# First expert layer: 16 register-addressed visits and two tiles of four 32-row quarters instead of 16 + 7 visits

**Profiler page.** The page is one execution under the profiler, slowest core; times in us unless marked ns, Lnnn a source line. Parts: engine busy times, 40 slices in busy tenths (PEclk is TensorE's granted clock), DMA queues, the critical chain, the costliest instruction groups (busy, mean ns, idle before and its releaser), DMA issues. The chain is left out here.

```text
span 2949.3 us, 38536 instructions
## 1 busy us (share of the span) xinstructions
PE 2715.0 (92%) x14743; PEld 2118.4 (72%) x14743; DVE 1757.2 (60%) x2731; ACT 1305.7 (44%) x2037; POOL 268.4 (9%) x250
## 2 busy tenths in 40 slices
PE   6999888979999979998799979999899899889998
PEld 4666567868888868888733337888688788877786
DVE  3799879468999956455500025555555455557554
ACT  3322265238888844442201115444454444446443
POOL 1000038001111010024100000003000000110000
PEclk8999989989999979999999999999999999989999
DMA  6565600349996132230789965442154445420442
GB/s 278 205 223 195 230 5 1 129 141 377 412 412 232 51 136 99 88 115 1 211 336 390 401 258 212 171 148 97 58 200 174 168 171 201 148 86 32 183 172 79
DMA packets 100598, 532.73 MB, mean 181 GB/s; under 512 B 15040, under 2 KB 19520, under 8 KB 76736
## 3 DMA queue, kind: packets, MB, share of 16 engines
q1 hardware_dynamic: 92928, 508.42, 46.6%
q0 software_dynamic: 6768, 20.45, 2.0%
q10 hardware_dynamic: 720, 1.40, 0.1%
HBM read 601.51 MB, written 22.56 MB: 212 GB/s over the span
## 5 line engine op out<-in xcount | busy, mean ns | idle before, releaser
L1488 PE MATMUL ps<-w_hi,x_hi 128*128 128x512 f32 x1136 | 454.0, 400 | 7.0 <-DVE x_lo L3472 3.4
L1490 PE MATMUL ps<-w_hi,x_lo 128*128 128x512 f32 x1136 | 447.2, 394 | 0.0
L1489 PE MATMUL ps<-w_lo,x_hi 128*128 128x512 f32 x1136 | 447.1, 394 | 0.0
L1488 PEld LDWEIGHTS ps<-w_hi,x_hi 128*128 128x128 f32 x1136 | 216.5, 191 | 52.1 <-DVE w_lo L3454 4.1
L1490 PEld LDWEIGHTS ps<-w_hi,x_lo 128*128 128x128 f32 x1136 | 216.1, 190 | 46.7
L1489 PEld LDWEIGHTS ps<-w_lo,x_hi 128*128 128x128 f32 x1136 | 216.4, 191 | 43.4
L1488 PE MATMUL ps<-w_hi,hidden_hi 128*128 128x512 f32 x536 | 210.8, 393 | 7.8 <-DVE hidden_lo L3459 6.0
L1488 PE MATMUL ps<-x_hi,w_hi 128*128 128x512 f32 (+1 forms) x512 | 203.9, 398 | 10.6 <-DVE w_lo L878 9.0
L1490 PE MATMUL ps<-w_hi,hidden_lo 128*128 128x512 f32 x536 | 208.9, 390 | 0.0
L1489 PE MATMUL ps<-w_lo,hidden_hi 128*128 128x512 f32 x536 | 208.7, 389 | 0.0
L1489 PE MATMUL ps<-x_lo,w_hi 128*128 128x512 f32 (+1 forms) x512 | 196.4, 384 | 0.0
(11 more groups left out here) (785 smaller groups left out, 5896.2 us busy)
## 6 DMA issues: line engine op xcount, KB each, us to landing
weights_A<-in_moe_gate SPq DMA_DIRECT2D x132, 512.0 KB
weights_B<-in_moe_up SPq DMA_DIRECT2D x132, 512.0 KB
weights_A<-in_ffn_gu SPq DMA_DIRECT2D x24, 2048.0 KB, 8.4
weights_B<-in_ffn_gu SPq DMA_DIRECT2D x20, 2048.0 KB, 8.3
weights_C<-in_moe_down SPq DMA_DIRECT2D x66, 512.0 KB
weights_D<-in_moe_down SPq DMA_DIRECT2D x66, 512.0 KB
weights_C<-in_ffn_down SPq DMA_DIRECT2D x24, 1024.0 KB, 7.1
second_weights<-in_moe_gate SPq DMA_DIRECT2D x44, 512.0 KB
```

The costliest lines, as they stand in the source:

```text
L1488: nc.tensor.matmul(out, w_hi, x_hi, start=first, stop=False)
L1489: nc.tensor.matmul(out, w_hi, x_lo, start=False, stop=False)
L1490: return nc.tensor.matmul(out, w_lo, x_hi, start=False, stop=last)
```

**Timings so far.**

- time, median of 3: 2949.66 us
- profiled execution, span: 2949.3 us
- PE busy: 2715.0 us, 92%
- DVE busy: 1757.2 us, 60%
- ACT busy: 1305.7 us, 44%
- DMA moved: 532.73 MB, mean 181 GB/s
- in_moe_gate and in_moe_up loads: 132 + 132 of 512 KB into weights_A and weights_B, 44 of 512 KB into second_weights
- DMA_INDIRECT gathers of the visits' rows, 640 to 1050 us: 21

**Task.**

```python
combine = jnp.sum(jax.nn.one_hot(expert_idx, N_EXPERTS) * wts[..., None], axis=1)
def expert(acc, p):
    wg, wu, wd, gate_col = p
    y = (jax.nn.silu(t @ wg) * (t @ wu)) @ wd
    return acc + gate_col[:, None] * y, None
out, _ = lax.scan(expert, jnp.zeros(t.shape, jnp.float32), (w_gate, w_up, w_down, combine.T))
```

**Patch.** There are 16 visits of 128 rows, and the expert of each comes from a register; an expert with more than 128 rows has several blocks. The experts' last blocks with the fewest rows, as many as there are blocks beyond 16, are cut into quarters of 32 rows. Eight quarters make two more tiles (16 and 17). A quarter has its own expert, and its weights are loaded in halves (1 MiB) under a condition; the products are in plain fp32, unsplit, as four matmuls of 32 columns side by side. Buffers X (areas A and B) and Y (C, D and the normed rows H) take turns. The routing has more steps. The loads of the next stage (A, B) are issued after the gathers of token tile 2 instead of during the last visit. Cut to the core:

```diff
-        NOV = (2 * tokens - 1) // P
-        NTILE = 16 + NOV
+        NFULL, NQUAD = 16, 2
+        NTILE = NFULL + NQUAD
+        NPART = 4 * NQUAD
...
+        HALVES = [(kind, t, half) for kind, t in (("G", 16), ("U", 16), ("G", 17), ("U", 17), ("D", 16), ("D", 17)) for half in range(2)]
+        SETS = "XYXYXYXYXYXY"
...
+                    def quad_refill(m, q):
+                        kind, i, half = HALVES[m]
+                        n = 4 * (i - NFULL) + q
+                        e = part_of[n]
+                        panel = (d["moe_down"][e * 2 + (2 * row0 + half)] if kind == "D" else
+                                 d["moe_gate" if kind == "G" else "moe_up"][e + row0][:, half * 2048:(half + 1) * 2048])
+                        sp.dma_start(quad_pair(SETS[m], q), panel, cond=in_use[n]).then_inc(s[f"quad_in_{SETS[m]}"], 16)
...
+                    quad_refill(1, 2)
+                    quad_refill(1, 3)
+                    sp.wait_ge(s["lo_done"], NPIECE)
+                    quad_refill(1, 0)
+                    quad_refill(1, 1)
+                    store(NFULL - 2)
+                    for m in range(2, len(HALVES)):
+                        sp.wait_ge(s["quad_used"], SETS.rindex(SETS[m], 0, m) + 1)
+                        for q in range(4):
+                            quad_refill(m, q)
+                        if m == 4:
+                            store(NFULL - 1)
+                    sp.wait_ge(s["rows_filled"], 16 * NQUAD)
+                    store(NTILE - 2)
+                    store(NTILE - 1)
+                    for w in range(2):
+                        sp.wait_ge(s[f"y{w}_in2"], 16)
+                    ring.load(sp, "A", len(HALVES), s["quad_used"])
+                    ring.load(sp, "B", None)
...
+                    def quad_half(m):
+                        kind, i, half = HALVES[m]
+                        pe.wait_ge(s[f"quad_in_{SETS[m]}"], 64 * SETS[:m + 1].count(SETS[m]))
...
+                        for part in range(2):
+                            for c in range(2):
+                                for q in range(4):
+                                    rows, cols = slice(32 * q, 32 * q + 32), slice(c * 512, (c + 1) * 512)
+                                    w = quad_slot(SETS[m], q, part)[:, cols]
+                                    if kind == "D":
+                                        k = 2 * half + part
+                                        last = nc.tensor.matmul(ps[rows, DB + c, :], quad_hidden[i][:, k, rows], w,
+                                                                start=(k == 0), stop=(k == 3))
+                                    else:
+                                        k = 4 * half + 2 * part + c
+                                        last = nc.tensor.matmul(ps[rows, GB if kind == "G" else UB, :], quad_x[i][:, k, rows], w,
+                                                                start=(k == 0), stop=(k == KD - 1))
+                        last.then_inc(s["quad_used"], 1)
...
+                    for m in range(4):
+                        quad_half(m)
+                    turn_x(NTILE - 1)
+                    for n in segment(NFULL):
+                        piece(n)
+                    turn_hidden(NTILE - 2)
+                    for m in range(4, 9):
+                        quad_half(m)
+                    turn_hidden(NTILE - 1)
+                    for m in range(9, 12):
+                        quad_half(m)
...
+                    link(V.tensor_tensor(taken[:], count, r("route_floor", 16), ALU.is_gt))
+                    link(V.tensor_tensor(blocks[:], taken[:], over[:], ALU.add))
+                    link(V.tensor_reduce(nblock[:], blocks[:], AX.X, ALU.add))
...
+                    link(V.tensor_reduce(place[:], pair[:, 0], AX.X, ALU.add))
+                    link(V.tensor_scalar(split[:], place[:], nblock[:, 0:1], -float(NFULL), ALU.subtract, ALU.is_lt))
+                    link(V.tensor_scalar(quarters[:], left[:], 32.0, 1.0, ALU.is_gt, ALU.add))
```

More of the change, by code:

```diff
@@ L42 @@
           ("cmp_spread", P), ("cmp_block", 8)]
-ROUTING = [("route_row", P), ("route_base", 16), ("route_over", 16), ("half_base", 16), ("half_over", 16), ("route_before", 256), ("tile_first", 24), ("token_id", 4)]
+ROUTING = [("route_row", P), ("route_floor", 16), ("route_key", 16), ("half_base", 16), ("half_over", 16), ("route_before", 256), ("tile_first", 24), ("token_id", 4)]
 RCOL, _n = {}, 0
@@ L131, in __init__ @@
         self.shift_rows = nc.dram_tensor("shift_rows", (2, D), F32, kind="Internal").ap()
-        self.y_slots = nc.dram_tensor("y_slots", (23 * P, D), F32, kind="Internal").ap()
+        self.y_slots = nc.dram_tensor("y_slots", (18 * P, D), F32, kind="Internal").ap()
     def sb(self, ctx, name, shape, dt=F32, side=None):
@@ L1508, in experts @@
         order, at = [], {}
-        for i in range(NTILE + 1):
+        for i in range(NFULL + 1):
             for kind, t in (("G", i), ("U", i), ("D", i - 1)):
                 for j in range(4):
-                    if 0 <= t < NTILE:
+                    if 0 <= t < NFULL:
                         at[kind, t, j] = len(order)
@@ L1520, in raw, with quad_slot, quad_pair @@
             return ring.buf["A" if kind == "G" else "B"][:, j * 1024:(j + 1) * 1024]
+        HALVES = [(kind, t, half) for kind, t in (("G", 16), ("U", 16), ("G", 17), ("U", 17), ("D", 16), ("D", 17)) for half in range(2)]
+        SETS = "XYXYXYXYXYXY"
+        half_at = {h: m for m, h in enumerate(HALVES)}
+        def quad_slot(name, q, part):
+            if name == "X":
+                return ring.buf["AB"[q // 2]][:, (q % 2) * 2048 + part * 1024:(q % 2) * 2048 + (part + 1) * 1024]
+            if q < 2:
+                return ring.buf["CD"[q]][:, part * 1024:(part + 1) * 1024]
+            return H[:, 4 * (q - 2) + 2 * part:4 * (q - 2) + 2 * part + 2, :].rearrange("p k t -> p (k t)")
+        def quad_pair(name, q):
+            if name == "X":
+                return ring.buf["AB"[q // 2]][:, (q % 2) * 2048:(q % 2 + 1) * 2048]
+            if q < 2:
+                return ring.buf["CD"[q]][:]
+            return H[:, 4 * (q - 2):4 * (q - 2) + 4, :].rearrange("p k t -> p (k t)")
         def segment(i):
@@ L1547, in experts @@
             pos = self.sb(ctx, "position", [P, nt + 1, 16])
[L1548 to L1551, removed]
+            over = self.sb(ctx, "blocks_beyond_first", [P, 16])
+            blocks = self.sb(ctx, "blocks", [P, 16])
+            taken = self.sb(ctx, "expert_taken", [P, 16])
+            nblock = self.sb(ctx, "block_count", [P, 1])
+            left = self.sb(ctx, "rows_of_last_block", [P, 16])
+            key = self.sb(ctx, "last_block_key", [P, 16])
+            place = self.sb(ctx, "last_block_place", [P, 16])
+            split = self.sb(ctx, "last_block_split", [P, 16])
+            quarters = self.sb(ctx, "last_block_quarters", [P, 16])
+            counts = self.sb(ctx, "fulls_and_quarters", [P, 2, 16])
+            first = self.sb(ctx, "firsts", [P, 2, 16])
+            reach = self.sb(ctx, "reaches", [P, 2, 16])
+            base = self.sb(ctx, "first_row", [P, 16])
+            limit = self.sb(ctx, "full_rows", [P, 16])
+            shift = self.sb(ctx, "quarter_shift", [P, 16])
             dest = self.sb(ctx, "destination", [P, nt, 16])
@@ L1561, in experts @@
             onehot = self.sb(ctx, "row_onehot", [P, nt * 2, P])
+            pair = onehot[:, 0:4, :].rearrange("p a (b c) -> p (a b) c", c=16).rearrange("p (w e) f -> p w e f", w=2)
+            below = pair[0:1].rearrange("p w e f -> p (w e) f")
             who = self.sb(ctx, "token_of_row", [P, NTILE], U32)
[L1563 to L1567, removed]
+            eid = self.sb(ctx, "expert_of_visit", [1, NFULL + NPART])
+            eid_i = self.sb(ctx, "expert_of_visit_int", [1, NFULL + NPART], U32)
+            busy = self.sb(ctx, "quarter_in_use", [1, NPART])
+            busy_i = self.sb(ctx, "quarter_in_use_int", [1, NPART], U32)
             xt = self.sb(ctx, "tile_rows", [P, 2, D])
@@ L1579, in experts @@
             third = self.sb(ctx, "third_rows", [P, 2, D])
+            quad_x = {NFULL + w: third[:, w, :].rearrange("p (k t) -> p k t", k=KD) for w in range(2)}
+            quad_hidden = {NFULL + w: a[:].rearrange("p (k t) -> p k t", k=4) for w, a in enumerate((sparts, part))}
             osq, odiag = onehot, part[:].rearrange("p (t n) -> p t n", t=nt)
@@ L1607, in _ @@
                         sp.dma_start(self.h_tok[t * P:(t + 1) * P, :], stage_rows[t]).then_inc(s["h_stored"], 16)
+                    visit, part_of, in_use = {}, {}, {}
                     def store(i):
                         sp.wait_ge(s["y_done"], 2 * i + 2)
-                        sp.dma_start(self.y_slots[i * P:(i + 1) * P, :], y[:, i % 2, :]).then_inc(s[f"stored{i % 2}"], 16)
-                    reg, in_use = {}, {}
-                    def refill(kind, i, j):
[L1617 to L1625, removed]
```

(191 more changed lines are left out.)

2 lines of the change are left out of this document (1 added, 1 removed).

**Estimate beforehand.** TensorE was taken to bound the visits, and loads the new phase. From 2949.7 us, 122.5 removed, 45 added for the phase and 5 for routing gave 2877 us, range 2858 to 2900.

**Effect.** New time over old: 0.9728, so faster.

The changed kernel takes 2869.84 us (median of 4, 2867.54 to 2872.41) against 2949.52 us: ratio 0.9728, 95% interval 0.9710 to 0.9746. That is 80 us less; 72.7 us less was forecast.

What follows compares the result with a forecast made beforehand.

Steps and rivals of the forecast that it cites:

- The removal: First expert layer: seven overflow visits leave TensorE's path at 17.5 us each, 122.5 us less.
- The routing, forecast at 5 us: Routing before the first visit: about twenty more small VectorE steps at 225 ns each add 5 us.
- The new phase, forecast at 45 us: Twelve added half-matrix steps: 4.4 us each, 53 us, taken as 45 for prefetched loads and a down product within the waits.
- That one overflow visit, and so one or two quarters, has rows: Overflow visits: estimated from the bytes, only one of seven has rows, so one or two of eight quarters load.
- That a step is 1.7 us of TensorE: Each of the twelve steps: sixteen matmuls, four 32-column ones together, 4 x 0.43 = 1.7 us of TensorE.
- That loads, not TensorE, bound the phase: Twelve-step phase: a set's 7.1 us load plus 1.7 us use sets the pace, 4.4 us a step.
- the load cycle that was charged: Two buffer sets, each used before refilling: 7.1 + 1.7 = 8.8 us for two steps, 53 us for twelve.
- the assumed case: Twelve-step phase: one block split, one or two of eight quarters load, holding the cycle near its 8.8 us price.
- That four 32-column matmuls run side by side: Twelve-step phase: four 32-column plain fp32 matmuls run together, as 64-column pairs do, with 0.43 us to the next group.
- The way to slower: All eight quarters in use: 4.2 MB a step, 10.2 us plus 1.7 us, phase 143 us, total 2975 us; slower 0.03.

**Why the time was forecast rightly, and the new phase wrongly.**

**The main cause.** The kernel went from 2949.5 to 2869.8 us because TensorE no longer computes seven overflow visits that had no rows. They took 123.05 us of its unbroken time in the trace before; with six of them left out of the old kernel and nothing added, it took 2840.8 us, 108.5 us less. The new phase of twelve half-matrix steps gives 39.5 us of that back, and a later start of the visits 5.6 in the trace of the changed kernel. The sum is -123.05 + 39.54 + 5.56 = -77.95 us up to the first result gather, in this pair of traces.

**The removal, forecast as 7 x 17.5 = 122.5 us from a TensorE that was full at 288 matmuls in 60 us: right.** A visit was 17.58 us. That the overflow visits moved next to nothing did not make them cheap: TensorE was busy for all of the 60 us in which 58 GB/s were moved.

**The routing, forecast at 5 us: right for the steps, not shown for the kernel's time.** From the products of the ranks to the list of each tile's rows, the routing takes 16.5 us after, against 11.4 before, and the first products start 5.56 us later. But three of the four other traces with the same routing have 17.8 us for that part, and their first products still start at 643.44 to 644.85 us, ahead of the 645.48 before. There the first gather of rows is used 6.2 us after its issue, against 11.1 in the changed kernel's trace and 9.9 before. So the longer routing delayed the visits in some traces and was made up for in others; what makes that gather early or late stays open.

**The new phase, forecast at 45 us and bound by its loads: the amount was near (39.5) by luck, the reason was wrong.** Three terms were off:

- *That one overflow visit, and so one or two quarters, has rows.* None has. The line of the conditional loads in the trace before (ns min/median/max, first and last start us) shows them at the length of a skipped issue; a load that is sent took 0.33 us there. Behind it, the last loads that are sent (start us, us for two issues and what lies between them):

```profile
L1630 SPq DMA_DIRECT2D weights_A<-in_moe_gate x28: 73/73/117, 908.8 to 1019.6; - x28
...
920.00 1.47 SPq L1628 DMA_DIRECT2D weights_C<-in_moe_down  x2
922.27 1.65 SPq L1628 DMA_DIRECT2D weights_D<-in_moe_down  x2
```

  The 173 GB/s between 920 and 940 us were not an overflow visit's: the last loads of visit 15, the last with an expert of its own, are issued from 920.00 to 923.92 us. The prediction went by the bytes alone. In the changed kernel the conditional issues are skipped as well (0.08 us; 0.34 us when the load was forced), and 0 GB/s move for 11.6 us of the phase.
- *That a step is 1.7 us of TensorE.* It is 3.46 us. The 0.43 us between two starts of paired matmuls in the later stage was read as the price of a matmul, while each plain fp32 matmul leaves two records there. The page before has 384 records of one of its groups, for 192 matmuls of the program:

```profile
L2492 PE MATMUL ps<-second_weights,x_turned 128*64 128x512 f32 x384 | 169.7, 600 | 0.0
```

  The Trainium skill, "FP8 and Floating Point Precision", section "TensorE Precision Notes", has true fp32 at four passes through the array. The trace agrees with a cost of that order: eight groups of 0.43 us for 16 matmuls, four side by side, are 0.86 us a matmul, while each of the fp32r products of a visit follows the one before by 0.23 us.
- *That loads, not TensorE, bound the phase.* With half of each step's matmuls left out the kernel took 2849.7 us, 20 us less, and the only wait of TensorE in the phase of the changed kernel is 1.3 us for a result copy.

Two errors thus met: the load cycle that was charged (7.1 us of load and 1.7 of use for every two steps, 53 us for twelve, cut to 45) was not run, and the TensorE time that was halved, 41.5 us instead of the 20 it would have made, took its place. Had the assumed case held, the time would have been further off, though still in the range: with two of the eight quarters loaded, 1 MiB in every step, the kernel took 2893.7 us, 17 us over the forecast, because a set's load (941.60 to 946.67 us, for one) outlasts the 3.46 us in which TensorE uses the other set, and because TensorE ran at a granted clock of 0.57 for 4 us behind a wait of 4.9 us.

**That four 32-column matmuls run side by side: right.** With two of the four left out everywhere the time was 2868.3 us, the same. The Trainium skill, "TensorE: Matmul & The Clock Gate", section "Why this matters for your kernels", has small-M matmuls run at the same time when each puts its output at its own 32 partitions of PSUM; the run agrees (53.63 against 53.73 us for the phase).

**The way to slower, 2975 us with all eight quarters loaded: half right.** With all eight loads forced, and no rows behind them, the kernel took 2950.1 us, no slower than before (ratio 1.0002, 0.9989 to 1.0015). The prediction put load and use in series, 143 us for the phase; from the last visit's hidden transposes to the gathers it took 135.81 us, which is 121.6 more than before the change. In series with the step as measured, 12 x (10.2 + 3.46) us would have been 164, so the two sets overlap, at least in part. TensorE's lower clock, 0.75 on average there, was in neither account. The gain is that of an input in which few quarters have rows.

What stays open: the 2 us that are lost between the first gather and the next stage. The trace shows a wait of 5.33 us for the last token tile's gather, which was 0.55 us behind another instruction before, and the next stage's 4 MiB of loads now start in that stretch, at 1001.92 us. That the one slows the other was not tried.

**What to carry to other kernels.**

A visit that a condition empties of its loads still costs all of its engine time: price it by the engine that is full, not by the traffic. Before a record's spacing is used as the price of an instruction, set the count of records against the count in the program. And when work depends on the data, look for the rows or transfers that show how much of it is in use: here the answer (none) turned a phase from load-bound to TensorE-bound, and forced loads measured the other two cases, 24 and 80 us.

**What the runs showed of the hardware that was not expected.**

- A plain fp32 matmul leaves two records in the trace, and groups of four with 32 columns each start every 0.43 us, the pace of pairs with 64 columns.
- A load that its condition skips holds the sync engine for 0.07 to 0.12 us, against 0.33 to 0.37 us for one that is sent.
- After TensorE had waited 4.9 us, its next 4 us of work ran at a granted clock of 0.57, a mix of 1.2 and 2.4 GHz, with groups of four 0.85 us apart; then 0.43 us again. With all eight quarters loaded, TensorE waited up to 13.3 us at a time in the phase, and the same matmuls took 74.41 us of TensorE at a mean granted clock of 0.75, against 50.01 us at 1.00.
